# Turned attention and pooling on banks divided anew, scatters alternating among four tiles, and mixing inputs loaded in the first stage

## The chip, the cores and the metric

One core of one Trainium2 chip runs the whole kernel. The metric is device microseconds of one execution, lower is better; several runs of each kernel are made and their median is compared. All times inside an execution are counted from the first instruction of the profiled execution.

## What is computed

The layer works on x of 1024 tokens by 1024 channels, all in float32:

```
h  = RMSNorm(x);  q | k | v | u = h @ W_in                      # 512 | 128 | 128 | 512 columns
A  = windowed attention, 8 heads of 64, 2 key/value heads, |t-s| <= 128, ALiBi, a sink logit per head
P  = per 128-channel group g of u: (mean over window 2/4/8/16 - token) @ pool_w[g], times pool_scale
y  = sigmoid(gate_A(h)) * (A @ W_bA) + sigmoid(gate_B(h)) * (P @ W_bB);   x = x + y @ W_out
x  = x + PEER(RMSNorm(x)): 8 heads, two key scores of 128 each, top 16 of 16x16 sums choose 16 of
     16384 experts; out = sum of gelu(h . u_e) * gate_e * v_e over the 128 chosen experts of a token
out = RMSNorm(x)
```

## The kernel before

The tokens are cut into eight tiles of 128. There are three stages.

**Stage one** (a block of its own, about 0 to 224 us) projects each tile with w_in, transposes q and k, and stores q, k, v, u and the transposed h in DRAM; beside it it folds the PEER query weights into the keys (`fold_keys`), and ScalarE's DMA queue clears the gate table of the experts in DRAM (`clear`, 4 MB per tile). At its end SyncE waits for all stores and loads the first tile's inputs of attention (`load_logit_inputs`, `load_values`). w_in lies in region1, where these inputs go too. A block ends for all engines together.

**The middle stage** is a loop of ten turns (`for i in range(TILES + 2)`), pipelined over tiles: turn i mixes tile i (attention, pooling, gates), finishes tile i-1 (branch products, gating, w_out, norm) and scores tile i-2 for the experts. Each engine has its own program in this order, and they meet through semaphores and rings of PSUM banks: `a_dve` (two banks), `a_act` (two), `b_dve` (two, for gate, out and branch products) and `turns` (two, for transposes and key scores). A ring's bank can be claimed when the bank that many places earlier has been emptied. The places in the rings, and the order in which SyncE streams the 2 MB weight blocks through three buffers, come from one list written out by hand.

In a turn TensorE does: transposes of h2 (i-2), eight logits (L823), the pooling sums (L832), score 0, four branch products (L888), score 1, gate 2, then for each head a triple of transposes of the exponentials (L852) and the product with v (L841) turn about, transposes of the pooled tile, gate 3, score 2, transposes of the merged tile (L899), gate 0, out 0 and 1 (L908), score 3, gate 1, and at the end transposes of the attention output (L864) and the pool_w product (L875). VectorE adds the bias to the logits (L1156), takes the maximum (L1160), subtracts for the pooling (L1172), divides by the softmax sum only on the attention output (L1186), scales the pool_w product (L1196), and empties gate (L1219), out (L1228) and branch (L1206) banks. ScalarE copies transposes, and computes the exponentials (L1003, and L1062 for the expert weights).

Between these VectorE runs the **routing**, in numbered steps: 96 steps per turn (`route(i, first, last)`), 24 for each chunk r of two expert heads of one tile (r = 4 tile + pair). A chunk's steps are: search the scores, choose, normalise the chunk before, sum duplicates of the chunk before (`add_same`, for tiles 0 to 3, ending with L1367), choose on. Turn i begins at chunk 4(i-2)-2. Steps 18, 42, 66 and 90 of a turn give ScalarE an exponential to do.

**The scatters.** For tiles 0 to 3, the dense tiles, GpSimd scatters the expert gates of a head into the table in DRAM: 16 indirect DMAs per head (L791), 8 heads of 4 tiles. A head needs its chunk (`cell_gate_ready`) and, so that duplicates fall in order, that the heads of the same tile before it have landed (`scattered[t]`). The order of heads is by 4 tile + head: 0.0 0.1 0.2 0.3, then 0.4 1.0 0.5 1.1 0.6 1.2 0.7 1.3, and so on, at the end 3.4 to 3.7. GpSimd's gathers for tiles 4 to 7 (L806) stand behind them.

**The last stage** multiplies the four dense tiles with all experts (`expert_u` L945, `expert_v` L958), while VectorE does the gathered experts of the other tiles (L1401, L1416). SyncE loads the rows of the gate table (`load_gate_rows`, L689) once all scatters have landed; `gate_experts` on VectorE (L1433) multiplies them in, from inside its last four chunks of routing, and `expert_v` needs that. The bank rings of this stage are its own.

## Time and profile before

| | us |
|---|---|
| median of three runs (2991.66 to 3002.26) | 2991.93 |
| profiled execution | 2992.01 |
| its span, first to last instruction | 2990.1 |
| TensorE busy (94% of the span) | 2815.3 |
| VectorE busy (76%) | 2259.8 |
| GpSimd busy (45%) | 1357.5 |
| ScalarE busy (17%) | 516.7 |

The busy shares are means over three stages with different limits. They say little about a change that lies in the first two; what matters there is which engine the others wait for in one turn, and when the scatters end.

### The profile page before, as it was taken

To read this page: it belongs to the slowest core of one execution; us is meant where nothing else is said; L and a number is where in the kernel's file an instruction comes from. 1 tells how busy PE (TensorE), PEld (TensorE's weight loads), DVE (VectorE), ACT (ScalarE), POOL (GpSimd) and SP (SyncE) were. 2 spreads that over 40 slices of the span, in tenths; PEclk is the share of its full clock that TensorE was granted. 3 is DMA by queue.
4 is the path that set the end of the run, shared out by engine and by line. 5 is a ranking of instruction groups with operands and counts; after the bars stand their busy time and mean duration, and the time that the engine had idled before them with its cause. 6 is when DMAs were issued, how large, how long until landed. Compare 5 with 4: busy or idle time off the path is not lost.

```text
span 2990.1 us, 24459 instructions
## 1 busy us (share of the span) xinstructions
PE 2815.3 (94%) x7528; PEld 1335.3 (45%) x7528; DVE 2259.8 (76%) x4426; ACT 516.7 (17%) x1424; POOL 1357.5 (45%) x1083
## 2 busy tenths in 40 slices
PE   7989998887898996999999999999999999999996
PEld 4655554443444543444444444444444444444443
DVE  0003258797978868888888888988888888888898
ACT  2222212112021211111111111111111111111112
POOL 1110006677777664044444444544444444445443
PEclk9999999999898998999999999999999999999998
DMA  8999775856557588399999999999999999999997
GB/s 311 348 384 307 244 248 181 258 182 204 182 180 238 186 253 299 139 375 405 400 413 412 415 411 415 419 411 419 412 410 411 418 414 419 395 415 406 410 410 282
DMA packets 343394, 1004.73 MB, mean 336 GB/s; under 512 B 34848, under 2 KB 207520, under 8 KB 258144
## 3 DMA queue, kind: packets, MB, share of 16 engines
q0 software_dynamic: 94496, 555.81, 45.9%
q1 hardware_dynamic: 232256, 413.80, 39.2%
q10 hardware_dynamic: 16512, 33.55, 2.9%
q8 instruction: 61, 1.00, 0.1%
q14 instruction: 69, 0.57, 0.1%
HBM read 938.05 MB, written 65.01 MB: 335 GB/s over the span
## 4 chain that ended last, share of the span: by engine, by line
PE 48%; DVE 22%; DMA 13%; issue 6%; POOL 1%; ACT 1%; DVEq 0%; POOLq 0%; ACTq 0%
PE bank L945 16%; PE bank L958 16%; DMA region<-in_peer_uv,chosen 13%; PE bank L937 5%; PE bank L908 3%; PE bank L927 3%; DVE region L1416 3%; DVE region L1401 3%; PE bank L823 2%; POOL region L806 1%; DVE region L1445 1%; DVE region L1248 1%; DVE region L1362 1%; DVE region L1359 1%; DVE again L1365 1%
## 5 line engine op out<-in xcount | busy, mean ns | idle before, releaser
L806 POOL DMA_INDIRECT region<-in_peer_uv,chosen x512 | 819.9, 1601 | 964.9 <-DVE region L1416 788.0
L945 PE MATMUL bank<-region 128*128 128x512 f32 x2048 | 888.9, 594 | 14.5 <-DMA region<-in_peer_u_t 7.8
L958 PE MATMUL bank<-region 128*128 128x512 f32 x2048 | 884.4, 592 | 0.1
L1401 DVE CUSTOM_DVE_ANT_0 region<-region 128x1024 f32<-128x1024 f32 x512 | 612.6, 1219 | 151.1 <-DMA region<-in_peer_uv,chosen 150.2
L791 POOL DMA_INDIRECT expert_gate_scratch<-region x512 | 507.7, 992 | 452.6 <-DVE region L1367 234.8
L1416 DVE SCALAR_TENSOR_TENSOR region<-region,coef 128x1024 f32<-128x1024 f32 x512 | 655.8, 1281 | 9.2
L945 PEld LDWEIGHTS bank<-region 128*128 128x128 f32 x2048 | 390.1, 191 | 508.3 <-issue 498.0
L958 PEld LDWEIGHTS bank<-region 128*128 128x128 f32 x2048 | 389.0, 190 | 490.3 <-issue 485.8
L1070 ACT ACTIVATE gelu<-dots 128x2 f32<-128x2 f32 x256 | 52.1, 204 | 1290.7 <-DVE dots L1401 1290.6
L937 PE MATMUL bank<-region 128*128 128x512 f32 x512 | 227.3, 598 | 1.1 <-issue 1.1
L927 PE MATMUL bank<-region 128*128 128x512 f32 x512 | 224.5, 592 | 3.4 <-ACT region L1043 3.4
L1445 DVE TENSOR_TENSOR region<-bank,region 128x512 f32<-128x512 f32 x256 | 175.3, 685 | 5.7 <-PE bank L958 5.1
L908 PE MATMUL bank<-region 128*128 128x512 f32 x256 | 122.0, 636 | 47.2 <-issue 32.9
L395 PE MATMUL bank<-region,hT 128*128 128x512 f32 (+1 forms) x384 | 145.8, 541 | 9.4 <-DMA region<-in_w_in 9.4
L927 PEld LDWEIGHTS bank<-region 128*128 128x128 f32 x512 | 96.7, 190 | 122.5 <-issue 118.6
L888 PE MATMUL bank<-region 128*128 128x512 f32 x256 | 121.6, 632 | 31.4 <-DVE region L1206 31.4
L937 PEld LDWEIGHTS bank<-region 128*128 128x128 f32 x512 | 97.2, 192 | 117.8 <-issue 117.8
L1433 DVE TENSOR_TENSOR region<-region 128x512 f32<-128x512 f32 x128 | 88.0, 687 | 78.6 <-ACT region L1078 78.5
L386 DVE COPY u_sb<-bank 128x512 f32<-128x512 f32 x8 | 5.5, 692 | 184.7 <-PE bank L395 184.7
L1073 ACT ACTIVATE coef<-gelu,weight 128x1 f32<-128x1 f32 x512 | 123.1, 287 | 8.4
L395 PEld LDWEIGHTS bank<-region,hT 128*128 128x128 f32 x384 | 75.2, 198 | 73.9 <-issue 63.7
L1078 ACT ACTIVATE region<-bank 128x512 f32<-128x512 f32 x128 | 75.2, 588 | 164.9 <-PE bank L945 164.8
(139 smaller groups left out, 1760.2 us busy)
## 6 DMA issues: line engine op xcount, KB each, us to landing
region<-in_w_gate SPq DMA_DIRECT2D x64, 1024.0 KB
region<-key_weight_scratch SPq DMA_DIRECT2D x64, 1024.0 KB
region<-in_peer_v SPq DMA_DIRECT2D x64, 1024.0 KB, 10.5
region<-in_peer_u_t SPq DMA_DIRECT2D x64, 1024.0 KB, 15.1
expert_gate_scratch<-region ACTq DMA_DIRECT2D x8, 4096.0 KB, 21.9
region<-in_w_out SPq DMA_DIRECT2D x32, 1024.0 KB
region<-expert_gate_scratch SPq DMA_DIRECT2D x128, 256.0 KB, 15.4
region<-in_bias_table SPq DMA_DIRECT2D x8, 1538.0 KB, 8.1
```

The lines of the kernel that those rows point to most:

```text
L395: last = nc.tensor.matmul(bank[:, 0:n], hT[:, k, :], win_sb[:, k, at:at + n], start=(k == 0), stop=(k == KC - 1))
L791: pool.indirect_dma_start(gates_of, bass.IndirectOffsetOnAxis(cell[:, r % CELLS, at:at + 1], 0), cell_gate[:, r % CELLS, at:at + 1], None) ...
L806: pool.indirect_dma_start(rows_uv[:, n % RING, :], None, peer_uv[:, :], bass.IndirectOffsetOnAxis(chosen[:, n:n + 1], 0)).then_inc(rows_in ...
L908: last = nc.tensor.matmul(bank[:, :], mT[:, k, :], weights[:, k, :], start=(k == 0), stop=(k == KC - 1))
L927: last = nc.tensor.matmul(bank[:, :], h2T_of(t, k), weights[:, k, :], start=(k == 0), stop=(k == KC - 1))
L937: last = nc.tensor.matmul(bank[:, :], hT_now[:, k, :], weights[:, k, :], start=(k == 0), stop=(k == KC - 1))
L945: last = nc.tensor.matmul(bank[:, 0:DT], u_rows[c % NU][:, k, :], h2T_dense[:, k, :], start=(k == 0), stop=(k == KC - 1))
L958: last = nc.tensor.matmul(bank[:, :], a_rows[c % NA][:, t * P:(t + 1) * P], v_rows[c % NV][:, half * BANK:(half + 1) * BANK], start=(q == ...
L1073: nc.scalar.activation(coef[:, at + j:at + j + 1], gelu[:, at + j:at + j + 1], ACT.Copy, scale=weight[:, n + j:n + j + 1]).then_inc(coef_r ...
L1401: nc.vector.tensor_tensor_reduce(out=row, in0=row, in1=h2_now[s % 2], scale=1.0, scalar=0.0, op0=ALU.mult, op1=ALU.add, accum_out=dots[:, ...
L1416: nc.vector.scalar_tensor_tensor(out=acc, in0=rows_uv[:, n % RING, D:2 * D], scalar=coef[:, at:at + 1], in1=x1_now if n % HK == 0 else acc ...
L1445: nc.vector.tensor_tensor(part, bank[:, :], part, ALU.add).then_inc(v_ring.free, 1)
```

## The change

- **Banks.** The rings `a_dve` and `a_act` go. The logits have two banks, `b_dve` has three, and `turns` has three and now holds the transposes of the probabilities, the pooling and the attention output too.
- **Attention turned.** ScalarE divides the exponentials by the softmax sum (`divide`, eight instructions of 128x384) as soon as VectorE has it (`soften`). All eight heads are then transposed (`turn_probs`) into a PT of eight heads, and the product has v as the stationary and the probabilities as the moving operand: it comes out transposed, as the branch products need it. VectorE's weighing and TensorE's transposes of the output go.
- **Pooling turned.** The band carries one over the window's count and minus one on the diagonal (three kinds of tile), u is the stationary operand, and the result is the transposed branch input. pool_w, scaled by pool_scale on VectorE, is multiplied into w_branch once, at the end of stage one (`fold_pool`, `pool_out`). VectorE's subtractions and scalings go.
- **Order.** On TensorE: gate 2, all transposes, pooling, gate 3, attention. On VectorE branches, softening and gates move among the routing steps. SyncE waits for the attention product before it loads the next values.
- **Scatters.** `SCATTER_TILES` gives the tile of each of the 32 heads; `cell` keeps all 16 chunks.
- **Stage one.** w_in lies in region2, the first tile's mixing inputs are loaded at tile 4, pool_w at tile 5, w_branch at tiles 6 and 7; the first part of w_in comes in two halves; an early Sqrt loads ScalarE's table.

```diff
-    BW = QH * CW + GROUPS
+    BW = QH * CW
...
-        win_sb = region1[:, 0:KC * 1280].rearrange("p (k n) -> p k n", k=KC)
+        win_sb = region2[:, 6144:6144 + KC * 1280].rearrange("p (k n) -> p k n", k=KC)
...
-        PT = take(2 * CW).rearrange("p (s b n) -> p s b n", s=2, b=3)
...
+        PT = take(QH * CW).rearrange("p (h b n) -> p h b n", h=QH, b=3)
...
+                            sp.dma_start(win_sb[:, 0:4, at:at + n],
+                                         w_in[0:4 * P, at:at + n].rearrange("(k p) n -> p k n", p=P)
+                                         ).then_inc(win_first, 16)
+                            sp.dma_start(win_sb[:, 4:8, at:at + n],
+                                         w_in[4 * P:8 * P, at:at + n].rearrange("(k p) n -> p k n", p=P)
+                                         ).then_inc(win_in[part], 16)
...
+                        if t == TILES - 4:
+                            sp.wait_ge(pads_out, 6 * 16)
+                            for stored in (qT_out, kT_out, v_out, u_out):
+                                sp.wait_ge(stored, 16 * 2)
+                            load_logit_inputs(sp, 0)
+                            load_values(sp, 0)
+                        if t == TILES - 3:
+                            sp.dma_start(pw_sb, pool_w.rearrange("p (g n) -> p g n", g=GROUPS)).then_inc(pool_in, 16)
+                            sp.dma_start(ps_sb, pool_scale).then_inc(pool_in, 16)
+                        if t >= TILES - 2:
+                            b = TILES - 1 - t
+                            sp.dma_start(wb_sb[:, b, :, :],
+                                         w_branch[b * ATT:(b + 1) * ATT, :].rearrange("(k p) n -> p k n", p=P)
+                                         ).then_inc(wb_in, 16)
...
-                    by_dve.filled(sp, TILES - 1, 0)
-                    load_logit_inputs(sp, 0)
-                    load_values(sp, 0)
...
+                    def pool_out(g):
+                        for c in range(2):
+                            bank = fold.filled(act, TILES + g // 2, 2 * (g % 2) + c)
+                            nc.scalar.activation(wb_sb[:, 1, g, c * BANK:(c + 1) * BANK], bank[:, :], ACT.Copy
+                                                 ).then_inc(fold.free, 1)
...
+                    nc.scalar.activation(small[:, 15:16], small[:, 14:15], ACT.Sqrt)
...
+                        if t == TILES - 2:
+                            dve.wait_ge(pool_in, 32)
+                            nc.vector.tensor_tensor(pw_sb, pw_sb, ps_sb.unsqueeze(2).to_broadcast([P, GROUPS, P]),
+                                                    ALU.mult).then_inc(pool_scaled, 1)
...
+                            if part == 0 and k == 4:
+                                pe.wait_ge(win_in[0], 16)
...
+                    def fold_pool(g):
+                        for c in range(2):
+                            bank = fold.claim(pe, TILES + g // 2, 2 * (g % 2) + c)
+                            nc.tensor.matmul(bank[:, :], pw_sb[:, g, :], wb_sb[:, 1, g, c * BANK:(c + 1) * BANK],
+                                             start=True, stop=True).then_inc(fold.full, 1)
...
+                    pe.wait_ge(pool_scaled, 1)
+                    pe.wait_ge(wb_in, 32)
...
-        CELLS = 8
+        CELLS = FIRST
+        SCATTER_TILES = (0, 0, 0, 0, 1, 0, 1, 0, 1, 2, 1, 2, 1, 2, 3, 2, 3, 2, 3, 1, 3, 2, 3, 0, 3, 1, 2, 3, 0, 1, 2, 3)
...
-                               ("key", i - 2, 1), ("gate", i, 2), ("gate", i, 3), ("key", i - 2, 2),
-                               ("mT", i - 1, 0), ("mT", i - 1, 1), ("gate", i, 0), ("out", i - 1, 0), ("out", i - 1, 1),
+                               ("key", i - 2, 1), ("gate", i, 2), *(("PT", i, hd) for hd in range(QH)), ("pool", i, 0),
+                               ("gate", i, 3), ("attn", i, 0), ("key", i - 2, 2), ("mT", i - 1, 0), ("mT", i - 1, 1), ("gate", i, 0), ("out", i - 1, 0), ("out", i - 1, 1),
                                ("key", i - 2, 3), ("gate", i, 1)):
...
-        a_dve = Ring(psum[0:2], sem("a_dve_full"), sem("a_dve_free"), 12)
-        a_act = Ring(psum[2:4], sem("a_act_full"), sem("a_act_free"), 10)
-        b_dve = Ring(psum[4:6], sem("b_dve_full"), sem("b_dve_free"), 2)
-        turns = Ring(psum[6:8], sem("turns_full"), sem("turns_free"), 2)
-        LOGITS, POOLED, ATTN, MIXED = 0, 8, 9, 10
-        PTR, MIXEDT, OT = 0, 8, 9
+        logits = Ring(psum[0:2], sem("logits_full"), sem("logits_free"), QH)
+        b_dve = Ring(psum[2:5], sem("b_dve_full"), sem("b_dve_free"), 3)
+        turns = Ring(psum[5:8], sem("turns_full"), sem("turns_free"), 3)
...
-                    a_act.filled(sp, t - 1, PTR + QH - 1)
-                    a_dve.emptied(sp, t - 1, POOLED)
+                    turns.filled(sp, 0, turn_at["PT", t - 1, QH - 1])
                     load_logit_inputs(sp, t)
-                    a_dve.filled(sp, t - 1, ATTN)
+                    turns.filled(sp, 0, turn_at["pool", t - 1, 0])
+                    if t in (1, TILES - 1):
+                        load_band(1 if t == 1 else 2)
+                    turns.filled(sp, 0, turn_at["attn", t - 1, 0])
                     load_values(sp, t)
...
-                heads = sorted((t * 4 + hd, t, hd) for t in range(DENSE) for hd in range(PEER_HEADS))
-                for _, t, hd in heads:
+                for place, t in enumerate(SCATTER_TILES):
+                    hd = SCATTER_TILES[:place].count(t)
...
-                        pe.wait_ge(mconst_in, 48)
-                    bank = a_dve.claim(pe, t, POOLED)
-                    for g in range(GROUPS):
-                        for b in range(3):
-                            last = nc.tensor.matmul(bank[:, g * P:(g + 1) * P], band_sb[:, b, g, :],
-                                                    uw[:, b, g * P:(g + 1) * P], start=(b == 0), stop=(b == 2))
-                    last.then_inc(a_dve.full, 1)
...
+                def turn_probs(t):
                     for hd in range(QH):
-                        pe.wait_ge(exp_ready, EXPS * t + hd + 1)
-                        bank = a_act.claim(pe, t, PTR + hd)
+                        pe.wait_ge(probs_ready, QH * t + hd + 1)
...
+                        last.then_inc(turns.full, 1)
+
+                def pool_means(t):
+                    pe.wait_ge(vu_in, 32 * t + 32)
+                    pe.wait_ge(band_in, 16 * (1 + (t > 0) + (t == TILES - 1)))
+                    bank = turns.claim(pe, 0, turn_at["pool", t, 0])
+                    for g in range(GROUPS):
+                        for b in range(3):
+                            last = nc.tensor.matmul(bank[:, g * P:(g + 1) * P], uw[:, b, g * P:(g + 1) * P],
+                                                    band_sb[:, b, g, :], start=(b == 0), stop=(b == 2))
+                    last.then_inc(turns.full, 1)
+
+                def weigh(t):
+                    turns.emptied(pe, 0, turn_at["PT", t, QH - 1])
+                    bank = turns.claim(pe, 0, turn_at["attn", t, 0])
+                    for g in range(KVH):
+                        for odd in range(2):
+                            for b in range(3):
+                                last = nc.tensor.matmul(bank[odd * HEAD_DIM:(odd + 1) * HEAD_DIM,
+                                                             g * 2 * P:(g + 1) * 2 * P],
+                                                        vw[:, b, g * HEAD_DIM:(g + 1) * HEAD_DIM],
+                                                        PT[:, 4 * g + odd:4 * g + 4:2, b, :],
+                                                        start=(b == 0), stop=(b == 2))
+                    last.then_inc(turns.full, 1)

                 def branch(t):
-                    if t == 0:
-                        pe.wait_ge(wb_in, 32)
-                    a_act.emptied(pe, t, OT)
-                    a_dve.emptied(pe, t, MIXED + 1)
...
                         score(i - 2, 1)
                     if now:
                         gate(i, 2)
+                        turn_probs(i)
+                        pool_means(i)
+                        gate(i, 3)
                         weigh(i)
-                        gate(i, 3)
                     if routed:
...
-                def weigh(t, r):
+                def divide(t):
+                    act.wait_ge(rden_ready, 2 * t + 2)
+                    for hd in range(QH):
+                        nc.scalar.activation(L[:, hd, :], L[:, hd, :], ACT.Copy, scale=rden[:, hd:hd + 1]
+                                             ).then_inc(probs_ready, 1)
+
+                def probs_turned(t, r):
                     for hd in range(QH):
                         if hd == 4:
                             weigh_experts(r)
-                        bank = a_act.filled(act, t, PTR + hd)
-                        if hd >= 2:
-                            act.wait_ge(pv_done, (QH - 1) * t + hd - 1)
-                        nc.scalar.activation(PT[:, hd % 2, :, :], bank[:, 0:CW].rearrange("p (b n) -> p b n", b=3),
-                                             ACT.Copy).then_inc(a_act.free, 1)
-                    turned(t, MIXEDT, mixedT)
-
-                def turned(t, place, to):
-                    bank = a_act.filled(act, t, place)
+                        bank = turns.filled(act, 0, turn_at["PT", t, hd])
+                        nc.scalar.activation(PT[:, hd, :, :], bank[:, 0:CW].rearrange("p (b n) -> p b n", b=3),
+                                             ACT.Copy).then_inc(turns.free, 1)
...
                 def h2_turned(t):
+                    if t == DENSE:
+                        act.wait_ge(cleared, 16 * TILES)
...
                     if now:
-                        weigh(i, r + 1)
+                        divide(i)
+                        probs_turned(i, r + 1)
+                        branch_input(i, "pool", opT)
+                        branch_input(i, "attn", oT)
...
                         score(i - 2, 3)
-                    if now:
-                        turned(i, OT, oT)
...
-                    bank = a_dve.filled(dve, t, POOLED)
-                    for g in range(GROUPS):
-                        part = slice(g * P, (g + 1) * P)
-                        last = nc.vector.scalar_tensor_tensor(out=mixed[:, part], in0=bank[:, part],
-                                                              scalar=rcount[:, g:g + 1], in1=uw[:, 1, part],
-                                                              op0=ALU.mult, op1=ALU.subtract)
-                    last.then_inc(a_dve.free, 1)
...
-                    softmax.add(nc.vector.tensor_tensor(den[:, :], rsum[:, :], sexp[:, :], ALU.add))
-                    softmax.wait(dve)
-                    softmax.add(nc.vector.reciprocal(rden[:, :], den[:, :]))
...
+                    nc.vector.tensor_tensor(den[:, :], rsum[:, :], sexp[:, :], ALU.add).then_inc(rden_ready, 1)
+                    dve.wait_ge(rden_ready, 2 * t + 1)
+                    nc.vector.reciprocal(rden[:, :], den[:, :]).then_inc(rden_ready, 1)
...
                                                                 op0=ALU.mult, op1=ALU.add))
                         topk.wait(dve)
                         if r < FIRST:
-                            if r >= CELLS:
-                                t, c = divmod(r - CELLS, CHUNKS)
-                                dve.wait_ge(scattered[t], 16 * CK * (c + 1))
...
-                    route(i, 0, 17)
+                    route(i, 0, 16)
                     for c in range(2):
                         for b in range(2):
                             if before:
                                 branch(i - 1, c, b)
-                            route(i, 17 + 6 * (2 * c + b), 23 + 6 * (2 * c + b))
+                            route(i, 16 + 5 * (2 * c + b), 21 + 5 * (2 * c + b))
                     if i > TILES:
-                        route(i, 41, 2 * STEPS)
+                        route(i, 36, 2 * STEPS)
                         break
                     if now:
                         soften(i)
-                    route(i, 41, 52)
+                    route(i, 36, 50)
                     if now:
                         gate(i, 2)
-                    route(i, 52, 66)
-                    if now:
-                        weigh(i)
-                    route(i, 66, 72)
+                    route(i, 50, 66)
                     if now:
                         gate(i, 3)
...
-                        finish(i)
-                a_act.emptied(dve, TILES - 1, OT)
+                turns.emptied(dve, 0, turn_at["key", TILES - 1, 3])
...
-    for b in range(3):
...
+                band[kind, :, b, g, :] = ((d >= -(w // 2)) & (d < w - w // 2)) * (np.float32(1.0) / n.astype(np.float32))
+            band[kind, :, 1, g, :] -= np.eye(P, dtype=np.float32)
```

## Rows read from the trace of the kernel before

**Rows 1.** Windows by stage: length, then busy time and count of each engine

```profile
278.40:354.40 76.00, 75.50 (x272) 40.67 (x272) 21.03 (x35) 18.12 (x37) 0.00 (x0) 1.00 0.69 223
...
587.80:717.36 129.56, 109.14 (x338) 54.34 (x337) 109.84 (x330) 23.54 (x48) 98.05 (x100) 0.92 0.65 202
...
1295.00:2950.00 1655.00, 1652.95 (x3851) 730.92 (x3850) 1420.74 (x1856) 247.67 (x879) 797.91 (x497) 1.00 1.01 410
```

**Rows 2.** Chain that ended last, around turn 4: start, length, engine, line

```profile
594.75 3.37 DVE nmax L1160
...
694.36 7.13 PE bank L908 x16
701.49 6.87 PE bank L927 x16
```

**Rows 3.** Timeline of TensorE: start, length, instruction, count, idle time before and releaser

```profile
224.04 1.62 PE L823 MATMUL bank<-region 64*128 64x384 f32 x2 [11.96 <-DVEq L92]
...
308.19 0.82 PE L852 MATMUL bank<-ident,region 128*128 128x128 f32 x6
...
316.53 0.61 PE L864 MATMUL bank<-ident,region 128*128 128x128 f32 x4
...
617.98 10.17 PE L888 MATMUL bank<-region 128*128 128x512 f32 x16 [7.10 <-DVE region L1206]
...
685.39 16.10 PE L908 MATMUL bank<-region 128*128 128x512 f32 x32 [10.70 <-issue]
...
1279.51 15.66 PE L945 MATMUL bank<-region 128*128 128x512 f32 x32 [4.80 <-ACT region L1078]
```

**Rows 4.** Timeline of VectorE, turn 4, chunk 12's last step, first gatings

```profile
588.84 1.13 DVE L1156 SCALAR_TENSOR_TENSOR region<-bank,region 128x384 f32<-128x384 f32 x2 [1.36 <-PE bank L823]
...
598.43 1.12 DVE L1172 SCALAR_TENSOR_TENSOR region<-bank,region 128x128 f32<-128x128 f32 x4
...
647.44 0.16 DVE L1179 TENSOR_TENSOR den<-rsum,sexp 128x8 f32<-128x8 f32 x1
...
679.14 0.68 DVE L1186 TENSOR_TENSOR region<-bank,rden 128x512 f32<-128x512 f32 x1
...
715.26 0.69 DVE L1219 TENSOR_TENSOR region<-bank,region 128x512 f32<-128x512 f32 x1 [6.49 <-PE bank L937]
716.15 0.87 DVE L1196 TENSOR_TENSOR region<-bank,ps_sb 128x256 f32<-128x256 f32 x2 [0.19 <-PE bank L875]
...
829.53 0.17 DVE L1367 TENSOR_TENSOR region<-region,again 128x16 f32<-128x16 f32 x1
...
1206.71 0.69 DVE L1433 TENSOR_TENSOR region<-region 128x512 f32<-128x512 f32 x1 [3.33 <-ACT region L1078]
...
1213.58 0.69 DVE L1433 TENSOR_TENSOR region<-region 128x512 f32<-128x512 f32 x1 [3.85 <-ACT region L1078]
```

**Rows 5.** The line of the scatters: duration ns min/median/max, first and last start

```profile
L791 POOL DMA_INDIRECT expert_gate_scratch<-region x512: 952/958/1784, 439.7 to 1173.8; - x171
```

**Rows 6.** Timeline of SyncE's DMA issues

```profile
223.85 0.35 SPq L709 DMA_DIRECT2D region<-in_band  x1
...
1190.64 2.22 SPq L689 DMA_DIRECT2D region<-expert_gate_scratch  x5
```

**Rows 7.** Timeline of ScalarE, turn 4

```profile
598.54 0.61 ACT L1003 ACTIVATE region<-region,nshift 128x384 f32<-128x384 f32 x1 [4.75 <-DVE sdiff L1168]
...
642.24 0.87 ACT L1014 ACTIVATE region<-bank 128x384 f32<-128x384 f32 x2 [6.60 <-PE bank L852]
...
679.95 0.23 ACT L1062 ACTIVATE shifted<-shifted 128x32 f32<-128x32 f32 x1 [12.90 <-DVE shifted L1281]
```

**Rows 8.** Waits of GpSimd over the whole span: us in total, times, longest

```profile
POOL expert_gate_scratch L791 <- DVE region L1367: 234.8, 2, 225.2
...
POOL expert_gate_scratch L791 <- DMA expert_gate_scratch<-region: 52.9, 11, 6.2
```

**Rows 9.** Timeline of GpSimd, the later of the two pauses

```profile
1032.61 0.96 POOL L791 DMA_INDIRECT expert_gate_scratch<-region  x1 [6.42 <-issue]
```

**Rows 10.** The line of the gate row loads, 1150 to 1300

```profile
DMA to landing us min/median/max: 2.5/8.2/15.9
```

143 lines of the change are left out of this document (46 added, 97 removed).

## The prediction

> **What bounds the kernel now.** I read the views in this order: the windows by stage, the chain that ended last, the waits and the timeline of each engine in one turn, and last the scatters on GpSimd. The windows show three regimes [rows 1]. In the last stage TensorE is busy 1652.95 of 1655 us, and the change touches nothing of it: it can only start earlier or later. Turns 0 to 2 of the middle stage are TensorE's too (turn 1: 75.50 of 76.00). Turns 3 to 6 take 129.5 us each with TensorE busy 109 and VectorE 110: neither is full, they wait for each other. The chain says how [rows 2]: VectorE's work from the row maximum at 594.75 on, then from 694.36 TensorE's out, score and gate, up to the next tile's logits.
>
> Two rows give the places [rows 3]. TensorE stands 7.10 us ahead of the third branch product and 10.70 us ahead of out: with two banks in that ring, out 0 needs the bank of gate 3, which VectorE empties only after step 72. VectorE then waits 6.49 us for gate 1 [rows 4].
>
> The third thing to see is GpSimd. Its 512 scatters run from 439.7 to 1174.8 us, and SyncE asks for the gate rows, which need all of them landed, at 1190.64 [rows 5, 6]. So the scatters have only about 10 us to spare, and they are a chain of their own beside the middle stage.
>
> **What the change does to a turn of 129.5 us.** Time 0 is turn 4's first logits on VectorE, 588.84. Gone from VectorE are the four pooled subtractions (1.12 us wide), the weighing (0.69) and the two scalings (0.87) [rows 4]: 2.7 us. What TensorE does: a pass of 512 columns takes 6.87/16 = 0.43 us [rows 2], so the 24 passes of 256 columns of the turned product take 5.2 us; the eight triples of transposes go at the pace of ScalarE's copies, 0.87/2 = 0.44 to 0.49 us [rows 7], 3.9 together: 9.1 us, where the old alternation took 8.3 (308.19 to 316.53) and the two rounds of four transposes and the pooling product, some 1.8, fall away [rows 3]. That is 1.0 to 1.5 us less per turn.
>
> New on ScalarE are eight divisions of 128x384 out of SBUF. The trace has none. Below stands the copy of the same size out of PSUM, 0.44 us, above it the exponential of the same size, 0.61 [rows 7]. I take 0.45, so 3.6 us; it is a plain copy. By the Trainium skill (ScalarE: Activation LUTs, Rules for kernel authors: about 0.3 us per instruction and 0.83 ns per element) it would be an estimated 0.62 us, 5.0 for eight; the copies of this trace run below that, and in turns 3 to 6 the difference is hidden by the wait at step 42 below.
>
> The new turn, walked through: sdiff is ready at 9.7; the first three branch products run on three banks, the fourth waits for the first emptying at 28 (a stall of about 5 us instead of 7). Softening moves from step 41 to 36, from 58.6 to 47.9. Divisions end at 51.5 to 53. Copies 0 to 3 of the turned probabilities follow, but ahead of copy 4 stands the exponential of the expert weights, which waits for step 42 at 58.3: so copy 7 ends near 60.6, and TensorE idles most of 48 to 60. Then pooling 2.8, gate 3 6.9, attention 5.2, score 2 6.9, the merged transposes 0.9, gate 0 6.9, and 2 to 3 us for the low clock after the pause (the out pair took 16.10 us after 10.70 us of idling [rows 3], where 32 passes of 0.43 are 13.7): 92. Out 0 needs a bank emptied long before, and the merged transposes copied by ScalarE, which first does the exponential of step 66; in this trace it stands at 679.95 [rows 7], in the new order step 66 comes at 89.4 plus the emptying of gate 3: 91.5. So both arrive together. Out, out, score 3, gate 1: 27.5, transposes 0.9, first logits 1.0: 121.9 against 129.5. **A turn gains 7.6 us.** Bounds: 3 (a division path 4 us later, all of it on TensorE) and 9 (no low clock).
>
> **What comes before.** Stage one: the ScalarE table loaded ahead and the split first load bring TensorE's first products forward, but it then waits for w_in's later parts anyway. The preloads (3 MB more on SyncE's queue from turn 4 on, w_branch earlier) lie beside TensorE's 23 us per tile; stores may land late. I take 0, bounds -1 and +4. Folding pool_w into w_branch costs TensorE 16 passes of 0.43, 6.9 us, at the end of the stage. That, and the preloaded logits inputs, lie in the pause in which TensorE waited 11.96 us: SyncE and TensorE started again together, at 223.85 and 224.04 [rows 3, 6], when GpSimd had seen its last stores, and GpSimd's stores are the same. So the preload buys little, and the fold costs nothing; without that cover it would be 6.9.
>
> Turn 0: the logits start at 224 as before. The divisions now need softening, some 20 us behind the first logits, so pooling and gate 3 wait for them; gate 3 starts near 254 and attention follows it. Turn 0 ends 1.5 us later (bounds -2 and +4). Turn 1: -1.3, turn 2: -1.5, both TensorE's. SyncE now waits for the attention product before it loads values and the later weights; for out 0 of turn 1 that leaves 8 us for 2 MB, inside the bound of +2.
>
> **The scatters decide.** Route chunk r (two expert heads of one tile) is ready when its duplicates are summed. The chunk that matters is 12, tile 3's first, ready at 829.53 + 0.17 [rows 4]. New: 0 + 1.5 - 1.3 - 1.5 - 2 x 7.6 - 1.6 (turn 5 up to there: the subtractions and the weighing) = -18.1, so 811.6.
>
> The new order first takes four heads of tile 0, then tile 1's first, whose chunk 4 is ready only at about 566 (a pause of some 28 us; the old order went on with tile 0); it pauses again for chunk 8 at about 687, and is at its place 14, tile 3's head 0, at about 792 to 798: it waits for chunk 12 until 812.5. From there 18 heads remain, and none of them has to wait for a landing. A head costs: 735.1 us less 52.9 of landing waits and some 9.3 of the second wait for a chunk (234.8 less 225.2, less an ordinary gap) [rows 8], by 32: 21.0 us; two pauses of about 6 us that no wait explains, the second at 1032.61 [rows 9], are in it. 18 x 21.0 = 378.5: the last is issued at 1191.0, landed 5.6 later at 1196.6.
>
> SyncE would be ready for the gate rows at about 1190.6 - 36 = 1155. So it now waits for the scatters until 1196.7, 6 us later than today, and the 36 us that the middle stage gains are lost there. A landing of gate rows took 2.5 to 15.9 us, median 8.2 [rows 10]; today SyncE's queue is full of expert weights, then only four gathers of GpSimd run beside them. I take 5. By the Trainium skill (DMA: Bandwidth & Descriptors, Queues, rings and completion order) an engine takes queue rows in turn, so the rows would not stand behind the gathers; behind all four (4 MB at some 400 GB/s) they would take 10 us more.
>
> VectorE's first gating is then at 1201.7 instead of 1206.71 (-5.0), and the 3.85 us that the second one waits for ScalarE's gelu [rows 4] are gone, since TensorE is ahead: -8.8. From there VectorE's work is the same up to the first dots, which release TensorE's steady stage (1279.51 [rows 3]). **Sum:** the profiled execution took 2992.0 us with a span of 2990.1, and its median of three runs is 2991.9. 2992.0 - 8.8 = **2983.2**.
>
> **Rivals.** (A) The forecast, scatters as the new bound: 0.55. (B) The scatters go faster: without the two pauses of 6 us, 2971; chance 0.17. For it: the rows name nothing that the two pauses wait for. Against: both lie in the last 14 heads, and 18 are left here. (C) The scatters stay hidden, and the middle stage's whole gain arrives (-18.1, the rest of turn 5 -6, turn 6 -7.6, turn 7 -3.5, the end -0.9): 2956. They would have to land by 1155, yet 18 heads without any pause (16 x (0.96 + 0.30) = 20.2) are 363 us from 812: it needs heads that cost 18 us, or chunk 12 near 770. 0.08. (D) The other side: the path softening, division, transposes, copies is serial where it overlapped before. If it makes turns 3 to 5 3 us longer each instead of shorter, chunk 12 is ready at 829.7 + 1.5 - 2.8 + 9 = 837.4, the gating at 1227.5, and the time 2992.0 + 20.8 - 3.8 = 3009. It decides from chunk 12 at 820.4 on, that is when less than half of the 18.1 us is gained; slower by over 0.5% needs 835. For it: TensorE's 12 us of idling at the divisions; against: 16 us of idling today. 0.10. (E) The loads in stage one hold TensorE up, or turn 0 does, by 8 us: 2991. 0.10.
>
> A rule that speaks against denser work on VectorE: GpSimd issues its scatters by software. The rows show 0.958 us in the median against 0.952 at the shortest, with VectorE 85% busy [rows 1, 5]; so I add nothing. The Trainium skill (SBUF — State Buffer, Who interferes with whom) has it that certain VectorE operations lock GpSimd out; by the rows they hardly do here.
>
> **Numbers.** 0.5%, 15 us, is about what a measurement of this kernel can tell from no change. Faster by more: C, a bit under half of B and the lower edge of A, 0.27. Slower by more: most of D and a tail of E, 0.10. The same: 0.63. The range of 2966 to 3001 takes in the bounds: down by no pauses (12) and 9 per turn (3), up by 3 per turn (9), stage one and turn 0 (6.5) and a slow landing (3). It leaves out C and part of D.
>
> **What would show it.** Turns 3 to 6 of 121 to 123 us; TensorE idle ahead of the transposes and hardly ahead of out; GpSimd waiting for VectorE ahead of scatter heads 4, 9 and 14; the last scatter near 1191 and VectorE idle some 30 us before its first gating, on the gate rows; the last stage unchanged in length. I am wrong if the scatters end before SyncE asks, if a scatter head takes another time than 21 us, or if chunk 12 comes at another time than about 812.

## The result, and the profile after

The kernel after took 2961.1 us in the median of four runs (2957.5 to 2969.1), the kernel before beside it 2992.8: ratio 0.9891, 95% interval 0.9862 to 0.9919. The forecast was 2983.2 with a range of 2966 to 3001, so the gain is more than three times the one foreseen and the time lies outside the range. Faster by over 0.5% had been given a chance of 0.27. The profiled execution took 2961.96 us with a span of 2960.2.

The windows by stage, after (columns as in [rows 1]): turn 1, turn 4 and the same length of the last stage.

```profile
275.69:348.05 72.36, 72.26 (x233) 35.91 (x232) 18.76 (x28) 20.92 (x44) 0.00 (x0) 1.00 0.73 239
568.55:688.74 120.19, 105.69 (x297) 51.44 (x296) 107.02 (x323) 27.18 (x56) 79.50 (x80) 0.93 0.70 218
1265.00:2920.00 1655.00, 1650.76 (x3843) 730.54 (x3842) 1418.61 (x1852) 246.55 (x878) 799.12 (x495) 1.00 1.00 410
```

A turn that TensorE bounds got 3.6 us shorter (76.00 to 72.36), one in which TensorE and VectorE wait for each other 9.4 (129.56 to 120.19). The last stage is TensorE's as before.

TensorE's timeline of turn 4, after (start, length, instruction, count, idle time before and releaser), against [rows 3]:

```profile
617.84 1.56 PE L870 MATMUL bank<-ident,region 128*128 128x128 f32 x9 [0.65 <-ACT region L1026]
621.85 2.52 PE L870 MATMUL bank<-ident,region 128*128 128x128 f32 x12 [2.45 <-ACT region L1034]
628.14 0.88 PE L870 MATMUL bank<-ident,region 128*128 128x128 f32 x3 [3.77 <-ACT region L1034]
628.81 4.58 PE L880 MATMUL bank<-region 128*128 128x128 f32 x24
...
640.19 3.29 PE L890 MATMUL bank<-region 128*64 128x256 f32 x24
...
660.21 14.00 PE L923 MATMUL bank<-region 128*128 128x512 f32 x32 [1.92 <-ACT region L1045]
```

L870 are the transposes of the probabilities, L880 the pooling, L890 the turned attention product, L923 is out. The idling is where it was forecast: at the transposes, first behind the divisions (L1026), then behind the copies (L1034), and 1.92 us instead of 10.70 ahead of out. But L890 takes 3.29 us, where 5.2 were put in.

ScalarE's timeline of after shows what the 1.92 us wait for: the exponential behind VectorE's step 66, which stands ahead of the copies of the merged tile that out needs.

```profile
658.95 0.23 ACT L1083 ACTIVATE shifted<-shifted 128x32 f32<-128x32 f32 x1 [7.77 <-DVE shifted L1277]
659.09 1.06 ACT L1045 ACTIVATE region<-bank 128x512 f32<-128x512 f32 x2
```

Then the scatters and what hangs on them, after. GpSimd's waits over the whole span (us in total, times, longest), the last step of chunk 12 on VectorE and the scatter that waits for it, SyncE's load of the gate rows, VectorE's first two gatings, and TensorE in the same stretch; each fence is one view.

```profile
POOL expert_gate_scratch L829 <- DVE region L1360: 277.6, 4, 217.0
...
POOL expert_gate_scratch L829 <- DMA expert_gate_scratch<-region,cell: 13.5, 4, 5.9
```

```profile
799.09 0.17 DVE L1360 TENSOR_TENSOR region<-region,again 128x16 f32<-128x16 f32 x1
...
1177.87 0.69 DVE L1426 TENSOR_TENSOR region<-region 128x512 f32<-128x512 f32 x1 [21.82 <-DMA region<-expert_gate_scratch]
1180.50 0.68 DVE L1426 TENSOR_TENSOR region<-region 128x512 f32<-128x512 f32 x1
```

```profile
800.02 0.96 POOL L829 DMA_INDIRECT expert_gate_scratch<-region,cell  x1 [16.55 <-DVE region L1360]
...
1170.24 0.96 POOL L829 DMA_INDIRECT expert_gate_scratch<-region,cell  x1 [0.30 <-issue]
```

```profile
1143.27 0.43 SPq L743 DMA_DIRECT2D region<-x_scratch  x1
1172.45 6.46 SPq L729 DMA_DIRECT2D region<-expert_gate_scratch  x6
```

```profile
1182.40 8.61 PE L960 MATMUL bank<-region 128*128 128x512 f32 x16 [11.47 <-ACT region L1099]
...
1198.40 27.15 PE L973 MATMUL bank<-region 128*128 128x512 f32 x58 [4.70 <-DVE region L1426]
```

SyncE has nothing more to do from 1143.7 on, and asks for the gate rows at 1172.45, 1.2 us behind the end of the last scatter. VectorE stands 21.82 us for them; before it stood 3.33 us at that place, and for ScalarE [rows 4]. So the scatters did become the bound, as forecast. In the chain that ended last they are now 9% of the span. From chunk 12 on the chain runs through them without a break, until the last has landed:

```profile
PE bank L960 20%; PE bank L973 20%; POOL expert_gate_scratch L829 9%; DMA region<-in_peer_uv,chosen 8%; PE bank L952 3%; DVE region L1409 2%; DVE region L1394 2%; PE bank L923 2%; PE bank L942 1%; PE bank L861 1%; DVE region L1438 1%; PE ba
```

### The profile page after: what moved, and what is told of

The parts are those of the page before. It is cut to its first block, busy times and chain, and to the rows that moved or that the text cites. A ratio compares the mean times of both kernels' runs of the same rounds, so it can differ in the third digit from the quotient of the medians.

```text
span 2960.2 us, 23789 instructions
## 1 busy us (share of the span) xinstructions
PE 2795.1 (94%) x7224; PEld 1303.9 (44%) x7224; DVE 2239.1 (76%) x4371; ACT 548.8 (19%) x1496; POOL 1361.7 (46%) x1083
## 4 chain that ended last, share of the span: by engine, by line
PE 50%; DVE 16%; POOL 10%; DMA 8%; issue 7%; ACT 1%; DVEq 0%; POOLq 0%; SPq 0%; ACTq 0%
PE bank L960 20%; PE bank L973 20%; POOL expert_gate_scratch L829 9%; DMA region<-in_peer_uv,chosen 8%; PE bank L952 3%; DVE region L1409 2%; DVE region L1394 2%; PE bank L923 2%; PE bank L942 1%; PE bank L861 1%; DVE region L1438 1%; PE bank L903 1%; DVE region L1352 1%; DVE region L1355 1%; DVE region L1244 1%
## 5 line engine op out<-in xcount | busy, mean ns | idle before, releaser
L829 POOL DMA_INDIRECT expert_gate_scratch<-region,cell x512 | 507.8, 992 | 450.0 <-DVE region L1360 277.6
L1438 DVE TENSOR_TENSOR region<-bank,region 128x512 f32<-128x512 f32 x256 | 175.2, 684 | 11.2 <-PE bank L973 10.4
L923 PE MATMUL bank<-region 128*128 128x512 f32 x256 | 114.4, 606 | 22.5 <-ACT region L1045 22.5
L1215 DVE TENSOR_TENSOR region<-bank,region 128x512 f32<-128x512 f32 x32 | 21.9, 685 | 106.6 <-PE bank L952 98.6
```

Source lines behind the costliest of these rows:

```text
L829: pool.indirect_dma_start(gates_of, bass.IndirectOffsetOnAxis(cell[:, r % CELLS, at:at + 1], 0), cell_gate[:, r % CELLS, at:at + 1], None) ...
L923: last = nc.tensor.matmul(bank[:, :], mT[:, k, :], weights[:, k, :], start=(k == 0), stop=(k == KC - 1))
L1438: nc.vector.tensor_tensor(part, bank[:, :], part, ALU.add).then_inc(v_ring.free, 1)
```

## The experiments

All ratios are against the kernel before, on the same chip. The median of that kernel was 2992.8 beside after, 2995.6 beside x1 to x4, 2994.0 beside x5 to x8 and 2994.5 beside x9 to x11, so a difference of two medians from different groups is uncertain by up to 3 us. The three columns of instants are from each profiled execution: when the scatter that waits for chunk 12 is issued, when SyncE asks for the gate rows, and VectorE's first gating.

| kernel | median us | ratio, 95% interval | chunk 12 | asked | gating |
|---|---|---|---|---|---|
| after | 2961.1 | 0.9891 [0.9862, 0.9919] | 800.0 | 1172.5 | 1177.9 |
| x1_no_tail | 2941.5 | 0.9816 [0.9798, 0.9835] | 799.4 | 1146.7 | 1157.5 |
| x2_old_order | 2949.2 | 0.9844 [0.9828, 0.9859] | - | 1156.3 | 1162.6 |
| x3_ready_order | 2950.5 | 0.9842 [0.9829, 0.9856] | - | 1151.8 | 1161.6 |
| x4_before_new_order | 2996.7 | 1.0000 [0.9990, 1.0009] | 826.2 | 1202.7 | 1208.8 |
| x5_ready_held | 2941.7 | 0.9823 [0.9807, 0.9839] | - | 1144.8 | 1159.6 |
| x6_ready_held_late_exp | 2950.4 | 0.9852 [0.9831, 0.9873] | - | 1151.4 | 1163.6 |
| x7_two_banks | 2979.3 | 0.9944 [0.9924, 0.9963] | 818.7 | 1192.8 | 1198.4 |
| x8_one_half | 2970.5, one run | - | 807.1 | 1182.7 | 1188.5 |
| x9_late_exp_out_first | 2939.4 | 0.9824 [0.9810, 0.9838] | - | 1144.3 | 1157.5 |
| x10_out_first | 2934.5 | 0.9800 [0.9786, 0.9813] | - | 1134.8 | 1147.8 |
| x11_no_preload | 2967.7 | 0.9904 [0.9889, 0.9919] | 804.5 | 1180.7 | 1186.1 |

### The scatters as the bound

**x1_no_tail** leaves out 64 of the 512 scatters and the waits for them, so those expert gates are missing from the output.

```diff
                     if hd:
                         pool.wait_ge(scattered[t], 16 * TOPK * hd)
+                    if hd == PEER_HEADS - 1:
+                        continue
```

> The kernel after, leaving out the scatters of the last head of each of the four tiles (64 of 512), so the expert gates of those heads are missing from the output. Theory S (the scatters set when the gate rows come, and VectorE's wait of 21.8 us for them is the whole of what can be won there): the scatters end at 1171.3 - 4 x 20.6 = 1089, SyncE asks for the gate rows when it is ready itself, at 1144, VectorE does its first gating at 1156 (when it is free) instead of 1177.9, and the time is 2961 - 21.8 = 2939 us. Rival T (TensorE or ScalarE would be late anyway, the wait is only the last of several that end together): the gating moves, the steady stage of TensorE moves by less than 8 us, the time is above 2953.

Measured: 19.7 us less than after, and VectorE no longer waits for the rows. Theory S holds: the wait was worth nearly its whole 21.8 us.

**x2_old_order** and **x3_ready_order** change one line, the first of the two new ones is that of x2, the second that of x3:

```diff
-        SCATTER_TILES = (0, 0, 0, 0, 1, 0, 1, 0, 1, 2, 1, 2, 1, 2, 3, 2, 3, 2, 3, 1, 3, 2, 3, 0, 3, 1, 2, 3, 0, 1, 2, 3)
+        SCATTER_TILES = (0, 0, 0, 0, 0, 1, 0, 1, 0, 1, 0, 1, 1, 2, 1, 2, 1, 2, 1, 2, 2, 3, 2, 3, 2, 3, 2, 3, 3, 3, 3, 3)
+        SCATTER_TILES = (0, 0, 0, 0, 0, 1, 0, 1, 0, 1, 0, 2, 1, 2, 1, 2, 1, 3, 2, 3, 2, 3, 2, 3, 1, 3, 2, 3, 1, 3, 2, 3)
```

> The kernel after with the order of the scatters of before (tile t's head h goes by 4 t + h); everything else as after. Theory S: a pause of only one head's length less ahead of tiles 1 to 3, since the old order goes on with the tile at hand; counted head by head with the chunks ready as in after (558.3, 678.5, 799.2 for the first chunks of tiles 1, 2, 3), 20.6 us a head and 5.2 for a head behind one of its own tile, the last scatter is issued at 1147, with the 16 us of unexplained pauses of before at 1163. The first gating is then between 1156 and 1169 and the time between 2939 and 2952: the new order costs 9 to 22 us of what the rest of the change gains. Rival O (the alternation over four tiles is what lets the scatters run fast, without it a head takes 21 us or more and waits for its landings): the scatters end at 1171 or later, the time is 2961 or more.

Measured: 11.9 us less than after. The last scatter starts at 1154.1, between the two counts. GpSimd waits more for landings (48.2 us in 10 waits, after 13.5 in 4) and less for chunks (223.4 in 2, after 277.6 in 4): the alternation over four tiles saves 35 us of landing waits and pays 54 us of waits for tiles that aren't ready. In this change the new order is a loss.

> The kernel after with a third order of the scatters, made from the times at which its chunks are ready: always a head that is ready and of another tile than the one before where there is one (0,0,0,0,0,1,0,1,0,1,0,2,1,2,1,2,1,3,2,3,2,3,2,3,1,3,2,3,1,3,2,3). Theory S: GpSimd pauses only at the start (tile 0's heads behind one another), the last scatter is issued at 1115, or at 1131 with 16 us of pauses as before had them, in either case ahead of SyncE's 1144. VectorE's wait of 21.8 us goes, the first gating is at 1156, the time 2939 us. Rival T: above 2953. Rival O: 2961 or more.

Measured: 10.6 us less than after, not 22. The last scatter starts at 1121.0, between the two counts, and a new wait takes the place of the old. TensorE's and GpSimd's timelines of x3_ready_order:

```profile
1141.65 8.70 PE L942 MATMUL bank<-region 128*128 128x512 f32 x16 [5.70 <-DMA region<-key_weight_scratch]
1151.15 34.60 PE L960 MATMUL bank<-region 128*128 128x512 f32 x80 [0.80 <-ACTq L92]
```

```profile
1121.00 0.96 POOL L829 DMA_INDIRECT expert_gate_scratch<-region,cell  x1 [0.30 <-issue]
1122.27 0.99 POOL L844 DMA_INDIRECT region<-in_peer_uv,chosen  x1 [0.31 <-issue]
```

Right behind the scatters GpSimd starts its first four gathers of expert rows, in the moment in which SyncE loads the last key weights (asked at 1122.25): TensorE's last score, and with it SyncE's expert weights, come 8 us later (1151.15 against 1143.19).

**x4_before_new_order** is the same order in the kernel before (with 15 slots for cells, which lie in another region, and ScalarE waiting for the cleared gate table before it writes there).

> The kernel before with only the new order of the scatters (and 15 slots for cells instead of 8, so that VectorE doesn't wait for landings). Theory S: its chunk 12 is ready at 829.7, the order waits for it, then 18 heads of 20.6: the scatters end at 1201 instead of 1174.9, ten us behind SyncE's 1190.6; the first gating at about 1208 instead of 1206.7 and its successor no longer late by 3.9, so 2989 to 2997 us, the same as before within what can be measured. Rival O (the new order is itself a gain): the scatters end at or before 1175, the time is 2985 or less. Rival P (the order was a loss of its own size): the gating comes at 1217 or later, the time is 3003 or more.

Measured: no change, as theory S has it; the gate rows are asked for at 1202.7. The last scatter starts 26.7 us later (1200.5 against 1173.8 [rows 5]), but SyncE wasn't ready before 1190.64 anyway [rows 6], and the first gating comes only 2.1 us later, since VectorE waited for ScalarE there [rows 4].

**x5_ready_held** is x3_ready_order with the gathers held back.

```diff
                     if n == 0:
-                        b_dve.filled(pool, 0, bank_at["branch", TILES - 1, 3])
+                        turns.filled(pool, 0, turn_at["key", TILES - 1, 3])
```

> The ready-first order of scatters (as x3_ready_order), and GpSimd's first four gathers of expert rows held back until TensorE has finished the last key product. In x3_ready_order these gathers started at 1122, beside SyncE's last key weights, TensorE waited 5.7 us more for those, and the last loads of SyncE came 8 us later than in after. Theory G (that collision is all that the order lost): TensorE starts its expert products at 1143, the first gating is at 1156 to 1160, the time is 2950.5 - 8 = 2942 us, as x1_no_tail. Rival T (another end comes right behind): 2947 or more.

Measured: 2941.7, as theory G has it. TensorE's expert products start at 1144.1.

### The turn

**x7_two_banks**: `b_dve = Ring(psum[2:4], ..., 2)` in place of `psum[2:5]`, and the 3 in `open_gates` a 2.

> The kernel after with two banks instead of three in the ring of branch, gate and out products (one bank stands idle). Theory of the prediction (the fourth bank claim stalls 5 us instead of the third's 7, and out finds a bank): the third branch product waits 7 us again, what follows is 3.5 us later, of which the wait ahead of the transposes (0.65) hides little, and out waits for gate 3's bank about as long as it now does for the merged transposes. Turns 3 to 6 take 123 to 124 us, the time is 2961 + 13 = 2974. Rival N (the third bank matters little, since the transposes wait for the divisions anyway): turns of 120 to 121, 2961 to 2964. Rival M (the third bank is most of the gain): turns of 128 or more, 2985 or more.

Measured: turn 4 takes 129.2 us, so nearly that of before (129.56), while turns 1 and 2 are as in after (72.4 and 99.9). So the turned products shorten the turns that TensorE bounds, and in turns 3 to 6 they give next to nothing without the third bank. TensorE's timeline of x7_two_banks, turn 4:

```profile
607.53 8.52 PE L903 MATMUL bank<-region 128*128 128x512 f32 x16 [9.09 <-DVE region L1202]
...
682.66 10.20 PE L923 MATMUL bank<-region 128*128 128x512 f32 x16 [5.40 <-DVE region L1215]
```

Rival M holds for the turn: without the third bank turns 3 to 6 lose 7 to 9 us each, where the theory of the prediction had 3 to 4. What the third bank alone would give the kernel before wasn't measured. The time is only 18.2 us longer, so less than M's 2985, because chunk 12 is only 18.7 later; what turns 5 and 6 lose behind it is hidden by the scatters. The expectation had no wait ahead of out 1; its bank waits for gate 0's emptying (L1215), which stands behind VectorE's step 80.

**x8_one_half**: all 24 passes of the attention product write to the lower 64 partitions, so half of the attention output is missing.

```diff
-                                last = nc.tensor.matmul(bank[odd * HEAD_DIM:(odd + 1) * HEAD_DIM,
+                                last = nc.tensor.matmul(bank[0:HEAD_DIM,
```

> The kernel after with all 24 passes of the attention product written to the same 64 partitions of the bank (the odd heads overwrite the even ones, so half of the attention output is missing); passes, columns and inputs are otherwise the same. Theory H (passes of 64 columns of weights into the lower and the upper half run beside each other, six and six): 24 x 0.215 = 5.2 us per turn, as predicted for the product, instead of 3.3. Rival W (a pass of this shape takes 0.137 us wherever it writes): 3.3 us as before.

Measured, TensorE's timeline of x8_one_half, turn 4:

```profile
647.24 5.39 PE L890 MATMUL bank<-region 128*64 128x256 f32 x24
```

5.39 us instead of 3.29: theory H. The passes of the even heads, into the lower half, and of the odd heads, into the upper, run beside each other, 1.64 times as fast as in a row. The Trainium skill (TensorEngine Tiling (Array Packing), Key Properties) states that different tiles of the array can load weights and multiply in parallel, and the trace agrees. By the table of the same page (Theoretical Speedup) 64 columns give a factor of up to 2, an estimated 2.7 us from the 5.39; the trace has 3.29, and the trace decides. In turn 1 the 2.1 us show in full (74.46 against 72.36), in turn 4 hardly (120.71 against 120.19), since there they take the place of the 1.92 us of waiting ahead of out.

**x6_ready_held_late_exp**, **x9_late_exp_out_first** and **x10_out_first** change ScalarE's order, all on top of x5_ready_held. The first edit is in x6 and x9, the second in x9 and x10:

```diff
                     for hd in range(QH):
-                        if hd == 4:
-                            weigh_experts(r)
...
+                    weigh_experts(r)
...
+                    if before:
+                        output(i - 1)
                     if i <= TILES:
                         weigh_experts(r + 2)
                     if before:
-                        output(i - 1)
                         measure(i - 1)
```

> As x5_ready_held, and ScalarE's exponential of the expert weights stands behind its eight copies of the turned probabilities instead of ahead of the fifth. In the kernel after, turn 4, ScalarE waits 4.46 us there for VectorE's step 42 (at 627.39) and TensorE 3.77 us for the fifth copy (at 628.14). Theory C (that place is on the path of turns 3 to 6): the turns take 116 to 118 us instead of 120.2, chunk 12 is ready 7 us earlier, the time is 10 to 16 us below x5_ready_held. Rival V (VectorE's chain sets the turn, TensorE's earlier products then wait elsewhere): the turns stay at 120 and the time within 3 us of x5_ready_held.

> As x6_ready_held_late_exp, and ScalarE copies the turned merged tile ahead of the exponential of the expert weights that waits for VectorE's step 66. In x6_ready_held_late_exp TensorE gained 4.4 us at the transposes and stood 7.23 us ahead of out for that copy (at 660.20), of the low clock after it two more. Theory Q (the copies of ScalarE behind its waits for VectorE are what hands the stall on): no wait ahead of out, gate 1 some 9 us earlier, so that VectorE's last gate and the next logits find TensorE ahead; the turns 3 to 6 take 113 to 116 us instead of 122.3, and the time is 2918 to 2930. Rival V (VectorE's own chain of some 118 us sets the turn): turns of 118 to 120, the time 2936 to 2942.

> As x5_ready_held, with only the copy of the turned merged tile ahead of the exponential of step 66; the exponential ahead of the fifth copy stays where it is. Theory Q: TensorE's wait of 1.9 to 2.6 us ahead of out goes and nothing else, the turns 3 to 6 take 118 us instead of 120.5, the time is 2941.7 - 9 = 2932. Rival V: turns of 120, 2940 to 2943.

Measured, in the order x6, x9, x10: turn 4 takes 122.3, 121.7 and 118.7 us (x5_ready_held 120.6). x6 is 9 us slower than x5, against both theories. TensorE's timeline of x6_ready_held_late_exp, turn 4:

```profile
621.67 2.44 PE L870 MATMUL bank<-ident,region 128*128 128x128 f32 x15 [2.45 <-ACT region L1032]
623.91 4.16 PE L880 MATMUL bank<-region 128*128 128x128 f32 x24
...
660.20 15.97 PE L923 MATMUL bank<-region 128*128 128x512 f32 x32 [7.23 <-ACT region L1044]
```

Pooling starts at 623.9 instead of 628.8, and out stands at 660.20 as before: the copy it needs waits on ScalarE for VectorE's step 66. All that TensorE won is idled away in one piece of 7.23 us, and then the 32 passes take 15.97 us instead of 14.00: from 660.2 to 664.0 the granted clock is 0.50 of full speed, the lower of its two levels (1.2 GHz), where after has 1.00 behind its 1.92 us of idling. x9 takes that wait away too, and the idling moves on to the transposes of h2, which wait for VectorE's norm. TensorE's and VectorE's timelines of x9_late_exp_out_first:

```profile
684.32 1.97 PE L933 MATMUL bank<-ident,region 128*128 128x128 f32 x8 [3.82 <-DVE region L1234]
686.22 10.34 PE L861 MATMUL bank<-region 64*128 64x384 f32 x16
```

```profile
694.04 0.56 DVE L1177 SCALAR_TENSOR_TENSOR region<-bank,region 128x384 f32<-128x384 f32 x1 [0.72 <-PE bank L861]
695.32 0.56 DVE L1177 SCALAR_TENSOR_TENSOR region<-bank,region 128x384 f32<-128x384 f32 x1 [0.72 <-PE bank L861]
```

The 16 passes of the logits take 10.34 us where they take 6.30 without an idle ahead of them; the granted clock is 0.50 from 684.3 to 696.6. VectorE, which here no longer finds its logits ready, waits 6.2 us for them instead of 2.2. Theory Q's count for x9 fell by this: it had turns of 113 to 116 us and at most 2930. The time, 2939.4, is that of rival V, though its turns of 118 to 120 didn't come either (117.0, 121.7, 121.7 and 119.6). No gain of x9 over x5 is shown: their ratios are 0.9824 and 0.9823. x10 changes only the place whose wait was short (1.92 us in after, 2.53 in x5): out starts at once, no new wait takes its place, and the turn and the time come out near theory Q (118 us and 2932). It is the fastest of all kernels here, 2934.5 us.

### Stage one

**x11_no_preload** takes the `if t == TILES - 4` block out and puts `load_logit_inputs(sp, 0)` and `load_values(sp, 0)` behind the last stores.

> The kernel after without the early load in the first stage: the logits inputs, the values and their u part of tile 0 are loaded when all stores have landed, as in before; the fold of the pooling weights, the table load and the split of the first weight load stay. Theory of the prediction (SyncE and TensorE started together on GpSimd's last stores, so the preload buys little): first logits within 1 us of after's 222.4, the time 2961 to 2963. Rival E (it is the preload that hides the load of the inputs): first logits at 226 to 230, chunk 12 and the end of the scatters as much later, the time 2965 to 2969.

Measured: 6.5 us slower than after in the median, with runs from 2961.0 to 2977.1. The intervals of the two ratios overlap, so a loss isn't shown beyond the noise; the median lies where rival E had it. The profiled execution, the slowest of the four, has the first logits at 224.21 us (after 222.37), where neither theory had them. Of this delay of 1.8 us 1.6 are there before the fold. Ahead of the first gate product TensorE's timeline has, in x11_no_preload and then in after,

```profile
240.16 9.98 PE L949 MATMUL bank<-region 128*128 128x512 f32 x16 [5.64 <-issue]
```

```profile
235.02 9.53 PE L952 MATMUL bank<-region 128*128 128x512 f32 x16 [2.79 <-issue]
```

SyncE issues the gate weights 1.9 us later (225.42 against 223.51), behind the loads of values. So in these two executions the preload bought next to nothing at the logits, as the prediction had it, but some 3 us at the gate weights, which neither theory named.

## Why the prediction missed

Three terms of the sum were mis-sized: the turned attention product (5.2 us put in, 3.29 measured), the 18 heads of scatters (378.5 put in, with a share of the two pauses, 371.2 measured without one) and the landing of the last scatter (5.6 put in, 1.2 measured). Two of the prediction's own signs of being wrong came: a head took 20.6 us instead of 21, and chunk 12 came at 799 instead of about 812.

**Right:** the mechanism. The scatters became what sets the gate rows, chunk 12 sets them, no scatter behind it waits for a landing; VectorE stood 21.8 us for the rows (some 30 were forecast); TensorE idles at the transposes and hardly ahead of out, which x7_two_banks shows to be the third bank's doing; turns 3 to 6 are 120.2 to 120.7 us (121 to 123 forecast); turns 1 and 2 got shorter, as TensorE's own work did. Of rival D, the slower serial path, nothing showed.

**Wrong:** sizes, and nearly all to one side. The first gating came at 1177.9 instead of 1201.7:

| term of the sum | forecast | measured | earlier by |
|---|---|---|---|
| stage one, up to the first logits | 0 | -1.7 | 1.7 |
| turn 0 | +1.5 | -1.0 | 2.5 |
| turns 1 and 2 | -1.3, -1.5 | -3.6, -4.2 | 5.0 |
| turns 3 and 4 | -7.6 each | -8.7, -9.4 | 2.9 |
| turn 5 up to chunk 12 | -1.6 | -1.8 | 0.2 |
| 18 heads | 378.5 | 371.2 | 7.3 |
| last scatter to the gate rows asked | 5.6 | 1.2 | 4.4 |
| asked to the first gating | 5 | 5.4 | -0.4 |

- *The attention product* was put at 24 passes of half of 0.43 us, 5.2 us, as if the halves of the bank were filled in a row. It takes 3.29. The transposes took 3.26 us where TensorE is the bound, with 3.9 put in. Together that is 2.55 us per turn, the whole miss of turns 1 and 2. In turn 0 it fits the size of the miss, but there the transposes themselves took 4.6 us, so what made that turn shorter isn't shown in full. x8_one_half shows the product's part.
- *Turns 3 and 4*: out started 90.7 us behind VectorE's first logits, forecast was 92. What sets this place is ScalarE's wait for step 66: in x6 TensorE is 5 us earlier and out starts no earlier, and in x10, where the copy no longer stands behind that wait, the turn is 1.8 us shorter than in x5.
- *The heads*: the 21.0 us contained the two pauses of about 6 us [rows 9]. The forecast kept them in, against rival B. None came in the last 18 heads: from the scatter of chunk 12 to the asking it is 372.4 us in after, 374.1 in x7, 375.7 in x8, 376.2 in x11 and 376.6 in x4, so 20.7 to 20.9 a head with the landing. The price of the pauses was wrong too: spread over 32 heads, the two put some 6.4 us into 18 heads, while rival B and the range counted 12. What the pauses are stays open, as no row names a wait, but their places are fixed. In all kernels here such a pause stands only ahead of the second scatter of a head, at places 7, 18 and 26 of the order, counted from 0. At 18 and 26 only the two kernels with the old order have it (5.57 and 6.42 us before, 1.72 and 3.90 in x2); at place 7 every kernel does, with 1.4 to 6.3 us, as in after:

```profile
627.73 0.96 POOL L829 DMA_INDIRECT expert_gate_scratch<-region,cell  x1 [5.43 <-issue]
```

- *The landing* of the last scatter was put at 5.6 us, near the 11 waits for landings [rows 8], 4.8 us each. It takes 1.2 us in after and in x2, 1.3 in x4. The difference goes with the load of the DMA engines: their mean busy share is 0.02 at the end of the scatters in after, and 1.0 in the waits of 5 us and more of before. One of the 11 waits showed it already, with a share of 0.01 (GpSimd's timeline of before):

```profile
489.18 0.96 POOL L791 DMA_INDIRECT expert_gate_scratch<-region  x1 [1.94 <-DMA expert_gate_scratch<-region]
```

The terms make up the 23.8 us, but for rounding. Behind the gating 2.6 us come back: TensorE's steady stage starts 33.4 us earlier than before, but then has one wait of 4.24 us, up to 2571.05, beside which VectorE stands 2.41 us for a gathered row. That leaves the 21.2 us between the forecast of 2983.2 and the profiled execution's 2961.96.

The divisions took 0.601 us each, and the eight together 4.16 us, not the 3.6 put in, since each starts before the one ahead of it has ended. Of the two figures that stood against each other, the estimate by the Trainium skill (ScalarE: Activation LUTs, Rules for kernel authors: about 0.3 us per ACTIVATE and 0.83 ns an element, so 0.62) was the nearer to one instruction's length; eight times it, 5.0, is further from the 4.16 than the 3.6 are. In turns 3 to 6 the difference cost nothing, as the forecast said, since the copies wait for step 42 behind it.

The range was too narrow on the side of the gain for one reason: its lower edge let the pauses vanish and the turns gain, but held the product and the short landing at one value each. The product had no row of its own kind; the landing had one, the 1.94 us above.

## What to carry to other kernels

When a second chain is forecast to become the bound, its own terms (a head, a landing) need bounds as wide as those of the chain that is being shortened, and a landing is read from the wait whose DMA load is nearest to the one that will be there, not from the mean of all waits. An order written out by hand for one chain should be made from the times at which its inputs are ready: of this change the order was the part that lost 10 to 20 us. And an idle stretch removed from an engine that isn't the bound can turn up again in one piece further on, as in x6 and x9, and cost more by the low clock than it did before; take away first the short wait that stands nearest to the bound's own chain, as x10 does.

## What the runs showed of the hardware

- Passes with 64 columns of weights into the lower and the upper 64 partitions of a bank overlap: 24 passes of 128x256 take 3.29 us, all into one half 5.39.
- After an idle of 3.8 to 4.1 us ahead of eight short transposes the 16 passes of the logits took 10.34 us instead of 6.30, with a granted clock of 0.50 of full speed throughout; after 7.2 us of idling 32 passes of 512 columns took 15.97 instead of 14.00, with 0.50 in the first 3.8 us; after 1.9 us of idling they took 14.00 at 1.00.
- Behind the last of a head's 16 scatters GpSimd waits for their landing 4.5 to 6.2 us while the DMA engines are busy (a share of 0.96 and more, before and x2), 3.0 with a share of 0.20 (x2) and 1.9 with 0.01 (before); SyncE goes on 1.2 us behind the very last one with 0.02 (after and x2).
- Four indirect gathers started beside the load of the last key weights made TensorE wait 5.7 us for those.
